# The final norm as one number per token, given as each token block is copied out

**Trace summary.** The page is one execution under the profiler, slowest core; times in us unless marked ns, Lnnn a source line. Parts: engine busy times, 40 slices in busy tenths (PEclk is TensorE's granted clock), DMA queues, the critical chain, the costliest instruction groups (busy, mean ns, idle before and its releaser), DMA issues.

```text
span 2223.0 us, 28398 instructions
## 1 busy us (share of the span) xinstructions
PE 2190.5 (99%) x10128; PEld 1732.7 (78%) x10128; DVE 1387.1 (62%) x2101; ACT 797.4 (36%) x1165; POOL 0.2 (0%) x4
## 2 busy tenths in 40 slices
PE   8999999999999999999999999999999999999998
PEld 6777788888886666788888877777788878888886
DVE  6666755455448887755554476677855557888743
ACT  5555432222225555322222224456622323222222
POOL 0000000000000000000000000000000000000000
PEclk9999999999999999999999999999999999999999
DMA  4112133333331211233333322222233333333332
GB/s 142 57 57 57 49 103 94 98 101 90 95 93 56 65 57 57 86 100 98 94 92 97 96 77 67 57 76 58 71 97 98 95 95 92 96 94 95 100 94 90
DMA packets 368643, 188.31 MB, mean 85 GB/s; under 512 B 8968, under 2 KB 368313, under 8 KB 368569
## 3 DMA queue, kind: packets, MB, share of 16 engines
q1 hardware_dynamic: 368569, 187.30, 29.4%
HBM read 185.18 MB, written 2.10 MB: 84 GB/s over the span
## 4 chain that ended last, share of the span: by engine, by line
PE 89%; DVE 6%; ACT 3%; issue 2%; DMA 0%; DVEq 0%; SPq 0%; ACTq 0%
PE lin L1714 77%; PE S L1777 1%; PE ob L1808 1%; PE S L1790 1%; PE S L1887 1%; DVE conv L1375 1%; PE ob L1916 1%; ACT w_hi L531 1%; PE lin L1742 1%; PE misc L1900 1%; PE S L1795 1%; ACT L802 0%; PE S L2043 0%; DVE w_lo L925 0%; PE ob L2071 0%
## 5 line engine op out<-in xcount | busy, mean ns | idle before, releaser
L531 ACT ACTIVATE w_hi<-raw 128x1024 fp32r<-128x1024 f32 x361 | 381.5, 1057 | 845.5 <-PE lin L1714 816.3
L925 DVE TENSOR_TENSOR w_lo<-raw,w_hi 128x1024 fp32r<-128x1024 f32 x361 | 441.1, 1222 | 201.4 <-ACT w_hi L531 200.5
L1714 PE MATMUL lin<-h_hi,w_hi 128*128 128x512 f32 x1928 | 495.7, 399 | 0.6
L1714 PE MATMUL lin<-h_lo,w_hi 128*128 128x512 f32 x1928 | 482.2, 392 | 0.0
L1714 PE MATMUL lin<-h_hi,w_lo 128*128 128x512 f32 x1928 | 477.8, 390 | 0.0
L1714 PEld LDWEIGHTS lin<-h_hi,w_hi 128*128 128x128 f32 x1928 | 358.6, 188 | 90.1 <-issue 15.9
L1714 PEld LDWEIGHTS lin<-h_hi,w_lo 128*128 128x128 f32 x1928 | 361.1, 188 | 74.4
L1714 PEld LDWEIGHTS lin<-h_lo,w_hi 128*128 128x128 f32 x1928 | 359.0, 188 | 74.6 <-issue 1.0
L1714 PE MATMUL lin<-gu_lo,w_hi 128*128 128x512 f32 x528 | 131.4, 389 | 0.0
L1714 PE MATMUL lin<-gu_hi,w_lo 128*128 128x512 f32 x528 | 131.4, 389 | 0.0
L1714 PE MATMUL lin<-gu_hi,w_hi 128*128 128x512 f32 x528 | 131.3, 389 | 0.0
(11 more groups left out here) (362 smaller groups left out, 2191.6 us busy)
## 6 DMA issues: line engine op xcount, KB each, us to landing
raw<-in_w_in_dram SPq DMA_DIRECT2D x108, 512.0 KB, 3.8
raw<-in_w_gate_dram SPq DMA_DIRECT2D x44, 512.0 KB, 3.8
raw<-in_w_up_dram SPq DMA_DIRECT2D x44, 512.0 KB, 3.7
raw<-in_ffn_up_dram SPq DMA_DIRECT2D x44, 512.0 KB, 3.8
raw<-in_w_down_dram SPq DMA_DIRECT2D x32, 512.0 KB, 3.8
raw<-in_w_out_dram SPq DMA_DIRECT2D x24, 512.0 KB, 3.6
raw<-in_ffn_down_dram SPq DMA_DIRECT2D x16, 512.0 KB, 3.7
raw<-in_w_down_dram SPq DMA_DIRECT2D x16, 384.0 KB, 3.4
```

The costliest lines, as they stand in the source:

```text
L531: act.activation(w_hi[u.slot][:, :, :], raw[u.slot][:, :, :], ACT.Copy).then_inc(hi_ready, 1)
L925: dve.tensor_tensor(w_lo[u.slot][:, :, :], raw[u.slot][:, :, :], w_hi[u.slot][:, :, :].bitcast(f32), ALU.subtract).then_inc(lo_ready, 1)
L1714: ins = pe.matmul(acc, (wh, wh, wl)[part][:, k, :], (hi, lo, hi)[part][:, k0 + k, :], start=first and part == 0 and k == 0, stop=last and ...
```

**Timings so far.**

| what | before |
| --- | --- |
| timed runs, median (lowest to highest) | 2221.03 us (2219.91 to 2222.41) |
| profiled execution, its own time | 2224.73 us |
| profiled execution, span | 2223.0 us |
| TensorE matmul busy | 2190.5 us (99%) |
| VectorE busy | 1387.1 us (62%) |
| ScalarE busy | 797.4 us (36%) |
| granted TensorE clock, mean | 0.996 |

**Computes.**

```python
def rmsnorm(x, w):
    xf = x.astype(jnp.float32)
    y = xf * lax.rsqrt(jnp.mean(xf * xf, axis=-1, keepdims=True) + NORM_EPS)
    return (y * w.astype(jnp.float32)).astype(x.dtype)
...
        x = x + conv_ffn(rmsnorm(x, norm_ffn[l]), ffn_up[l], ffn_conv_w[l], ffn_conv_b[l], ffn_down[l])
    return rmsnorm(x, norm_final)
```

**Change tried.** VectorE now multiplies each tile of `xT` by the norm's weight in the last residual, in place of the plain copy, and no longer makes `h_hi` and `h_lo` there. TensorE turns tiles 0 to 3 of all four token blocks right behind the last product, then sums the squares by eight narrow products so that each token block's sums stand on the partitions of its tokens, then turns tiles 4 to 7. ScalarE makes `rs_tok`, one number per token (128x4). Each token block's first half is copied out by ScalarE and its second half by VectorE, both with `rs_tok` as the scale. The four stores are now one token block each. The table load for logarithm and exponential stands ahead of the last down projection.

```diff
-        new = place(64 * 1024)
-        fin = new("fin", [P, KT, SEQ])
+        new = place(88 * 1024)
         out_tok = new("out_tok", [P, NB, DM])
+        new = place(105 * 1024)
+        rs_tok = new("rs_tok", [P, NB])
...
+        second_half = (ob, lin[(V_DN[2] + KT - 2) % 2], lin[(V_DN[2] + KT - 1) % 2], misc)
...
-                for f in range(4):
-                    sp.wait_ge(fin_out, 2 * f + 2)
-                    sp.dma_start(out[0].rearrange("(b p) d -> p b d", p=P)[:, :, 2 * P * f:2 * P * f + 2 * P],
-                                 out_tok[:, :, 2 * P * f:2 * P * f + 2 * P]).then_inc(stored, 16)
+                for b in range(NB):
+                    sp.wait_ge(fin_first, b + 1)
+                    sp.wait_ge(fin_second, b + 1)
+                    sp.dma_start(out[0, P * b:P * b + P, :], out_tok[:, b, :]).then_inc(stored, 16)
...
+                act.preload_act_table_set("natural_log_exp_and_others")
                 residual(U_DN[2], 3, V_DN[2], R_DN[2], True)
-                act.preload_act_table_set("natural_log_exp_and_others")
-                token_scale(6)
-                for f in range(KT):
-                    act.wait_ge(fin_tr, f + 1)
-                    act.activation(out_tok[:, :, P * f:P * f + P], S[f % 4][:, :].rearrange("p (b c) -> p b c", b=NB),
-                                   ACT.Copy).then_inc(fin_out, 1)
+                act.wait_ge(ss_done, 6)
+                act.activation(rs_tok[:, :], misc[:, 0:16 * NB:16], ACT.Ln, scale=1.0 / DM, bias=eps_col).then_inc(rs_ready, 1)
+                act.wait_ge(rs_ready, 13)
+                act.activation(rs_tok[:, :], rs_tok[:, :], ACT.Exp, scale=-0.5).then_inc(rs_ready, 1)
+                act.wait_ge(rs_ready, 14)
+                for b in range(NB):
+                    act.wait_ge(fin_tr, b + 1)
+                    act.activation(out_tok[:, b, 0:SEQ], S[b][:, :], ACT.Copy, scale=rs_tok[:, b:b + 1]).then_inc(fin_first, 1)
...
+            def last_residual():
+
+                dve.wait_ge(ss_done, R_DN[2] // KT - 1)
+                dve.memset(sq_sum[:, :], 0.0).then_inc(sq_sums, 1)
+                for f in range(KT):
+                    v, r, u = At(V_DN[2] + f), At(R_DN[2] + f), At(U_DN[2] + 3 * f + 2)
+                    split(u)
+                    if f < KT - 1:
+                        split(u + 1)
+                    dve.wait_ge(sq_ready, r.of(1, 1))
+                    leave(v, u)
+                    dve.tensor_tensor(xt[r.slot][:, :], lin[v.slot][:, :], xT[:, f, :], ALU.add).then_inc(evac, 1)
+                    dve.wait_ge(evac, v.of(1, LIN0))
+                    dve.tensor_scalar(xT[:, f, :], xt[r.slot][:, :], vec[:, R_FINAL + f:R_FINAL + f + 1], None, ALU.mult)\
+                       .then_inc(fin_step, 1)
+                    if f < KT - 1:
+                        dve.wait_ge(sq_ready, r.of(1, 1 + CREDIT))
+                        dve.wait_ge(sq_sums, r.of(1, 2))
+                        dve.tensor_tensor(sq_sum[:, :], sq_sum[:, :], sq[:, :], ALU.add).then_inc(sq_sums, 1)
+                        split(u + 2)
+
             def final():
                 dve.wait_ge(rs_ready, 14)
-                for f in range(KT):
-                    dve.scalar_tensor_tensor(fin[:, f, :], xT[:, f, :], vec[:, R_FINAL + f:R_FINAL + f + 1], rsB[:, :],
-                                             ALU.mult, ALU.mult).then_inc(fin_step, 1)
+                for b in range(NB):
+                    dve.wait_ge(fin_tr, NB + b + 1)
+                    dve.tensor_scalar(out_tok[:, b, SEQ:DM], second_half[b][:, :], rs_tok[:, b:b + 1], None, ALU.mult)\
+                       .then_inc(fin_second, 1)
...
-                residual(V_DN[2], U_DN[2] + 2, R_DN[2], G_AFTER_DN[2], 3)
+                last_residual()
                 final()
...
             def final():
-                for f in range(KT):
-                    pe.wait_ge(fin_step, f + 1)
-                    if f >= 4:
-                        pe.wait_ge(fin_out, f - 3)
-                    for b in range(NB):
-                        ins = pe.transpose(S[f % 4][:, b * P:(b + 1) * P], fin[:, f, b * P:(b + 1) * P], table("ident"))
+
+                def turn(b, half, bank):
+                    for f in range(4 * half, 4 * half + 4):
+                        c = P * (f % 4)
+                        ins = pe.transpose(bank[:, c:c + P], xT[:, f, b * P:(b + 1) * P], table("ident"))
                     ins.then_inc(fin_tr, 1)
+
+                pe.wait_ge(fin_step, 4)
+                for b in range(NB):
+                    turn(b, 0, S[b])
+                pe.wait_ge(sq_sums, R_DN[2] + KT + 1)
+                pe.wait_ge(sq_ready, R_DN[2] + KT + CREDIT)
+                for b in range(NB):
+                    for part, first in ((sq_sum, True), (sq, False)):
+                        ins = pe.matmul(misc[:, 16 * b:16 * b + 16], part[:, P * b:P * b + P], table("ones")[:, 0:16], start=first,
+                                        stop=not first)
+                ins.then_inc(ss_done, 1)
+                pe.wait_ge(fin_step, KT)
+                for b in range(NB):
+                    if b == 3:
+                        pe.wait_ge(rs_ready, 13)
+                    turn(b, 1, second_half[b])
...
                 residual(U_DN[2], V_DN[2], gu_hi, gu_lo, ff_parts, (ff_step, g - 1, g))
-                sum_squares(R_DN[2])
                 final()
```

More of the change, by code:

```diff
@@ L386, in three_blocks @@
         sd_hi = sem("sd_hi")
-        mg_sig, mg_step, fin_step, fin_tr, fin_out = sem("mg_sig"), sem("mg_step"), sem("fin_step"), sem("fin_tr"), sem("fin_out")
+        mg_sig, mg_step, fin_step, fin_tr = sem("mg_sig"), sem("mg_step"), sem("fin_step"), sem("fin_tr")
+        fin_first, fin_second = sem("fin_first"), sem("fin_second")
         exact_done = sem("exact_done")
```

**Estimate beforehand.** TensorE was taken to bound the kernel up to the last product, then a chain of small steps, then the stores. Terms summed to 0.5 us later to 1.5 earlier, likeliest 0.5 earlier: 2220.5 us, range 2218.7 to 2222.2.

**After the run.** New time over old: 0.9983, so close to no change.

The changed kernel took 2217.17 us (median of 20 runs, 2215.46 to 2218.92) against 2221.05 us before (20 runs, 2219.21 to 2222.80): a ratio of 0.9983, 95% interval 0.9977 to 0.9989.

What follows compares the result with a forecast made beforehand.

Steps and rivals of the forecast that it cites:

- A turned group of four costs 0.86 us, so the turns ahead of the sum of squares cost 3.4.: TensorE behind the last product: 0.60 us copied and 0.26 waited per group; the first four groups end at about 2210.3.
- Eight narrow products cost 0.41 us each, 3.3 us in all.: Sum of squares on TensorE: two weight loads of together 0.41 us per product, despite only 16 columns; ends at 2213.6.
- So the first store starts half a microsecond later than before.: Behind root, second turns and VectorE's first copy (0.69 us), the first store can start at about 2215.3, against 2214.82.
- A table load of 1.28 us, two long activations and the first product of the norm leave the path.: Between last residual sum and first turned tile: these go, the load moving ahead of a stage where ScalarE mostly waits.
- The end follows the first store, and longer rows move a little faster.: Final stores: 2.1 MB take some 6.1 us at about 345 GB/s; rows four times as long give back half a microsecond.
- The way to a slower end, narrow products of 5 us,: Sum of squares on TensorE: products outlast their loads, first store starts 2 us late, end at 2223.0; slower given 2%.

**Why the prediction was wrong.**

It forecast 2220.5 us, no measurable change, in a range of 2218.7 to 2222.2. Measured were 2217.17 us, 3.9 us less than before (a change of 0.17%).

The main cause of the gain: half of the turns run on TensorE while the other engines still work on the last sum and the squares, so that the first copy follows the root at once (0.04 us in place of 1.96). With all turns put back behind the root, the tail, from the last residual sum to the end, grew from 11.81 to 14.00 us; it is 15.64 us in the kernel before. Of these 2.2 us, about 1.0 is the clock: with TensorE kept busy in its two waits the tail was 13.01 us. The other 1.2 are the order. A further 1.0 us is the longer rows of the stores: with 1 KB rows put back alone the tail was 12.83 us. These are single traces, each of one thing put back into the changed kernel.

The rest of the 3.83 us, about 0.6, no run isolates. Some 0.2 of it is a dip in the stores of the one trace of before: they took 8.18 us there, and 7.92 to 7.97 in the three other traces with 1 KB rows. The timeline of before also has VectorE's first scaling pass, 0.76 us between root and first turn, which is gone.

- *A turned group of four costs 0.86 us, so the turns ahead of the sum of squares cost 3.4.* This step failed. The 0.86 us were read where they stood in the trace of before, behind 2.3 us in which TensorE had no work, and the granted clock there was 0.50. In the changed kernel TensorE goes straight from the last product to the turns, at 1.00, and a group takes 0.44 us: the first sixteen turns took 1.75 us. They ended 0.3 us behind the last squares (2205.23 and 2204.94), so they all but fit into a wait that was there anyway: with all turns behind the root, the root came no sooner, 3.96 us behind the last residual sum either way. With TensorE fed through that wait in the kernel before, the clock stayed at 1.00 and a group took 0.66 us, set by the scaling pass. The Trainium skill, page "TensorE: Matmul & The Clock Gate", section "What's actually happening", says that the throttled clock is the default and that activity releases it. These runs agree, with 0.50 behind the wait and 1.00 without one.
- *Eight narrow products cost 0.41 us each, 3.3 us in all.* Too high as well: they took 1.79 us, 0.22 each. The 0.41 us were the two weight loads of one product that stands between streams of 512 columns. The loads of the other such product, ahead of which TensorE had been idle, show 0.30 us, and so do those of each narrow product, but the narrow products start 0.22 us apart.
- *So the first store starts half a microsecond later than before.* Mainly from these two terms it was put 7.94 us behind the last residual sum (2215.3 - 2207.36); it came at 4.85 us. Of the 3.1 us between, 1.3 are the turns and 1.5 the narrow products. This is most of what the forecast missed; another 0.7 us lie in the stores, below. Its own terms came to no gain, half a microsecond lost and given back: the half microsecond of gain in the 2220.5 us came from none of them.
- *A table load of 1.28 us, two long activations and the first product of the norm leave the path.* Mis-sized too, in the other direction. The load ran beside the product of the last squares, which ended 0.12 us sooner, and with the load alone moved ahead the first store came 0.07 us sooner. The first of the two products was not on the path at all: it ended at 2208.11 us, and the last squares at 2208.72. The shorter activations saved 0.86 us, which the later end of the narrow products took back. The load holds nothing up where it now stands, at 2082.16 us: ScalarE still waits 0.38 us before its next piece, as its timeline shows:

```profile
2082.16 1.28 ACT L902 ACT_TABLE_LOAD   x1
2083.83 1.06 ACT L534 ACTIVATE w_hi<-raw 128x1024 fp32r<-128x1024 f32 x1 [0.38 <-PE lin L1742]
```

- *The end follows the first store, and longer rows move a little faster.* The mechanism held: the stores ran without a break from the first to the end in both kernels but for one dip before. Its size was put at half a microsecond. From the first store to the end the changed kernel gained 1.2 us, of which rows of 4 KB gave 1.0, at about 400 GB/s in place of 340.
- *The way to a slower end, narrow products of 5 us,* did not come: 1.79 us.

**What to carry to other kernels.**

Read the granted clock of a stretch before carrying a TensorE duration from it into another order of the work: the same turns cost 0.86 us behind an idle stretch and 0.44 us right behind a product. Work that doesn't depend on a reduction's result (here the turns, once the scale is given at the copy) goes ahead of the wait for it: here that was worth 1.2 us by the order and 1.0 us by the clock it keeps up. A piece that the chain of waits names is worth only what separates it from the work that ends beside it, here about 0.1 us of 1.28.

**What the runs showed of the hardware that wasn't expected.**

- In the run with all turns behind the root the clock fell to 0.50 within the first group of turns, although TensorE had only been idle for 1.6 us ahead of the narrow products and 0.7 us behind them. With both waits filled with turns of a constant tile it stayed at 1.00.
- Four stores of 512 KB moved at about 340 GB/s in rows of 1 KB and 400 in rows of 4 KB, with the first of them issued at the same point, 4.86 us behind the last residual sum. The Trainium skill, page "DMA: Bandwidth & Descriptors", section "Where 436 GB/s comes from", says that the HBM side binds transfers between HBM and SBUF at about 358 GB/s, one core's half of what two cores share. The short rows stay below that on average, the long ones do not, so here the measurement decides: 358 was no ceiling for these stores of a program on one core.
- What comes ahead of the tail varies from one execution to the next by up to 4.7 us (the last residual sum starts at 2202.69 to 2207.36 us in the eight traces), while the tail of the changed kernel repeated within 0.03 us in two.
